# Attention-first order of the input projections in a two-layer hybrid trunk

### Which function is being tuned?

```python
for l in range(2):
    h = rmsnorm(res, norm_mix_g[l])
    u, dq, dk, dv, fq, fk, fv, fg = split(h @ w_in[l])      # 1024 -> 256, 512, 512, 512, 256, 256, 256, 4
    ssm = glu(gelu(scan(u)))                                  # 16 groups of 64 complex states, 8 tiles of 128
    p = softmax(causal(dq @ dk.T / 8))                        # two maps for each head
    diff = rmsnorm((p[0] - lam * p[1]) @ dv)
    cum = cumsum(log_sigmoid(fg + forget_b))
    fox = softmax(causal(fq @ fk.T / 8 + cum_q - cum_k)) @ fv
    res = res + concat(ssm, diff, fox) @ w_out[l]
    h = rmsnorm(res, norm_ffn_g[l])
    res = res + (swiglu(h) if l == 0 else top2_experts(h))
return rmsnorm(res)[:, 16:]
```

### What was edited?

On TensorE, u, dq and dk are projected first, then the scores of the first three units are issued. The projections of dv, fv, fg and fq/fk become fillers of steps 0 to 9; a step also holds one differential unit. In layer 0 the 8 state-space tiles run in steps 0 to 9 as well, on TensorE, VectorE and GpSimd, and GELU moves to step 10; in layer 1 they stay ahead of the units, beside dq and dk, and GELU is at step 0. Three steps without a unit (GAP) lie between the differential and the forgetting units. The score and probability buffers take the fifth ring slot, so the weights have four. A slot is free when the last group that reads it is full in its bank; before, TensorE waited for its own last group of each chunk and then counted it.

```diff
-        s_buf = [cut(attn, 0, 2, L), cut(attn, 544, 2, L), cut(region["sinT"], 1088, 2, L)]
-        e_buf = [cut(attn, 1088, 2, L), cut(attn, 1632, 2, L), cut(region["sinT"], 544, 2, L)]
-        a_buf = cut(attn, 2176, 2, L)
-        aT_tail = cut(late, 7744, 2, 3, 64)
-        aT = cut(late, 5024, 2, 2, 2 * P)
+        s_buf, e_buf = ([cut(ring, 4 * SLOT + 544 * (3 * j + i), 2, L) for i in range(3)] for j in range(2))
+        a_buf = cut(ring, 4 * SLOT + 544 * 6, 2, L)
+        aT, aT_tail = cut(attn, 816, 2, 2, 2 * P), cut(attn, 1840, 2, 3, 64)
...
-        SLOTS = [0, 1, 2, 3, 4, 0, 1, 2] * DEPTH
+        SLOTS = [0, 1, 2, 3, 0, 3, 1, 2] * DEPTH
...
-            eng.wait_ge(chunk_used, max(i for i in range(before) if slot_of(i) == slot) + 1)
+            take(eng, last_group[max(i for i in range(before) if slot_of(i) == slot)])
...
-            for name, lo, hi in (("u", 0, 256), ("fvg", 2304, 2564), ("dq", 256, 768), ("dk", 768, 1280),
-                                 ("dv", 1280, 1792), ("fqk", 1792, 2304)):
+            for name, lo, hi in (("u", 0, 256), ("dq", 256, 768), ("dk", 768, 1280), ("dv", 1280, 1792),
+                                 ("fvg", 2304, 2564), ("fqk", 1792, 2304)):
...
-        EARLY = (15, 13)
+        GAP = 3
+        STEPS = len(UNITS) + GAP + 2
+        FILLERS = {0: ("dv0",), 1: ("dv1",), 2: ("dv2",), 3: ("fv0",), 4: ("fv1",), 5: ("fv2",), 6: ("fg0",),
+                   7: ("fqk0",), 8: ("fqk1",), 9: ("fqk2", "fqk3")}
+        FORGET_AT = 7
+        GELU_AT = (10, 0)
+        def at(s):
+            if 0 <= s < KIND_UNITS:
+                return s
+            if KIND_UNITS + GAP <= s < len(UNITS) + GAP:
+                return s - GAP
+            return None
...
             def mixer_inputs(l, n):
...
+                for m in range(2):
+                    features(l, n, "u", m, m == 0)
+                for j in range(2 * DH):
+                    features(l, n, ("dq", "dk")[j // DH], j % DH)
+                    if l:
+                        if j == 0:
+                            ssm_weights(l)
+                        tile_of_states(l, j)
+                if l == 0:
+                    ssm_weights(l)
+                scores(l, 0)
+                scores(l, 1)
+                if l:
+                    tile_of_states(l, NST)
+                    tile_of_states(l, NST + 1)
+                scores(l, 2)
...
+            def attention(l, n):
+                for s in range(STEPS):
+                    if l == 0 and s < NST + 2:
+                        tile_of_states(l, s)
+                    for key in FILLERS.get(s, ()):
+                        filler(l, n, key)
+                    if s >= 0 and at(s + 3) is not None:
+                        scores(l, at(s + 3))
+                    if heads_last_at(s - 1):
+                        values(l, at(s - 1))
+                    if heads_last_at(s - 2) and UNITS[at(s - 2)][0] == "d":
+                        head_norm(l, at(s - 2))
+                    if at(s) is not None:
+                        turn_probs(l, at(s))
+                    if s == GELU_AT[l] + 2:
                         glu(l)
...
-                        if t:
-                            pe.wait_ge(bank_full[groups[name][0]], groups[name][1] + 1)
-                            pe.sem_inc(chunk_used, 1)
+                        last_group[where[f"out{l}{half}"]] = name
...
+                if l:
+                    for i in range(NST):
+                        if i not in VECTOR_TURNS:
+                            rotate(i)
                 for u in range(KIND_UNITS):
                     unit_probs(l, u)
+                    if l == 0 and u < NST and u not in VECTOR_TURNS:
+                        rotate(u)
...
+                for s in range(STEPS):
+                    if at(s + 2) is not None:
+                        unit_scores(l, at(s + 2))
+                    if at(s + 1) is not None:
+                        unit_probs(l, at(s + 1))
+                    if l == 0 and s < NST:
+                        ssm_scan(l, s)
+                    if s == GELU_AT[l]:
+                        gelu(l)
+                    if s == GELU_AT[l] + 1:
                         gelu_end(l)
+                    if s == FORGET_AT:
+                        forget_gate(l)
+                    if s == FORGET_AT + 1:
+                        decay(l)
+                    if heads_last_at(s - 3) and UNITS[at(s - 3)][0] == "d":
+                        head_norm(l, UNITS[at(s - 3)][1])
+                    if s - GELU_AT[l] in (3, 4):
+                        glu(l, s - GELU_AT[l] - 3)
```

More of the change, by code:

```diff
@@ L108, in build @@
         xtok = cut(late, 0, 3, D)
-        s_buf = [cut(attn, 0, 2, L), cut(attn, 544, 2, L), cut(region["sinT"], 1088, 2, L)]
-        e_buf = [cut(attn, 1088, 2, L), cut(attn, 1632, 2, L), cut(region["sinT"], 544, 2, L)]
-        a_buf = cut(attn, 2176, 2, L)
-        aT_tail = cut(late, 7744, 2, 3, 64)
-        aT = cut(late, 5024, 2, 2, 2 * P)
+        s_buf, e_buf = ([cut(ring, 4 * SLOT + 544 * (3 * j + i), 2, L) for i in range(3)] for j in range(2))
+        a_buf = cut(ring, 4 * SLOT + 544 * 6, 2, L)
+        aT, aT_tail = cut(attn, 816, 2, 2, 2 * P), cut(attn, 1840, 2, 3, 64)
         o_buf_t, sq_o_t, rs_t = sb("o_buf", 2 * L), sb("o_square", 2 * L), sb("rstd", L)
-        t_dve2, t_pool2 = cut(late, 7744, L), sq_o_t[:, 0:L]
+        t_dve2, t_pool2 = cut(late, 7744, L), cut(attn, 2224, L)
         rs0_t = sb("rstd_first", L)
@@ L204, in build @@
         dslot_full = [ctx.enter_context(nc.semaphore(f"dense_slot_full{s}")) for s in range(DRAW)]
-        slot_full = [ctx.enter_context(nc.semaphore(f"slot_full{s}")) for s in range(RING)]
-        chunk_used = ctx.enter_context(nc.semaphore("chunk_used"))
+        slot_full = [ctx.enter_context(nc.semaphore(f"slot_full{s}")) for s in range(RING - 1)]
         mslot_full = [ctx.enter_context(nc.semaphore(f"expert_slot_full{s}")) for s in range(MRING)]
@@ L272, in build, with first_use @@
         where = {c[0]: i for i, c in enumerate(chunks)}
+        last_group = {}
+        def first_use(i):
+            return not any(slot_of(c) == slot_of(i) for c in range(FIRST_PART * (i // FIRST_PART), i))
         def chunk_ready(pe, name):
@@ L334, in build, with heads_last_at @@
         N_CLEAR = 2 * BLOCKS - NE + 1
-        EARLY = (15, 13)
-        POOL_PHASES = 6
+        GAP = 3
[4 more added lines that the diff above has]
+        GELU_AT = (10, 0)
+        POOL_PHASES = 6
+        def at(s):
[4 more added lines that the diff above has]
+            return None
+        def heads_last_at(s):
+            return at(s) is not None and heads_last(at(s))
         VECTOR_TURNS = (2, 5)
@@ L353, in turned_states @@
                 eng.wait_ge(ev("x_pool"), before_layer(l, "x_pool") + i + 1 - sum(j < i for j in VECTOR_TURNS))
-        GLU_AT = 2
-        SSM_AT = [{6: 0, 7: 1, 8: 2, 9: 3, 10: 4, 11: 5, 12: 6, 13: 7},
-                  {0: 0, 1: 1, 3: 2, 4: 3, 6: 4, 7: 5, 9: 6, 10: 7}]
         def phase_tile(engine, step, i, tmp):
@@ L402, in mm @@
                 return nc.tensor.matmul(o, lhsT, rhs, start=start, stop=stop)
-            def done_with_chunk(ins):
-                ins.then_inc(chunk_used, 1)
             def transposed_params():
@@ L475, in ssm_out @@
                 ins.then_inc(ev("y_done"), 1)
-            def mixer_inputs(l, n):
[L478 to L485, removed]
-                            pe.sem_inc(chunk_used, 1)
[L487 to L498, removed]
-                            pe.wait_ge(bank_full[groups[name][0]], groups[name][1] + 1)
-                            pe.sem_inc(chunk_used, 1)
-                    steps.append(f)
-                w = chunk_ready(pe, f"u{l}")
-                for m in range(2):
[L505 to L533, removed]
@@ new lines, in features, with tokens @@
+            def features(l, n, cname, i, rhs_ready=False):
+                w = chunk_ready(pe, f"{cname}{l}")
+                lo, m = (256, FH) if cname == "fvg" else (P * i, P)
+                key = "fg" if cname == "fvg" else cname
+                project(n, f"z{l}{key}{i}", w, lo, m, rhs_ready)
+                last_group[where[f"{cname}{l}"]] = f"z{l}{key}{i}"
+            def tokens(l, cname, key, cols, t):
+                w = chunk_ready(pe, f"{cname}{l}")
+                q0, qn = TT[t]
+                name = f"z{l}{key}{t}"
+                b = open_group(pe, name)
+                for k in range(KD):
+                    ins = mm(b[0:qn, 0:cols], hT[:, k, q0:q0 + qn], w[:, k, 0:cols], k == 0, k == KD - 1)
+                close_group(ins, name)
+                last_group[where[f"{cname}{l}"]] = name
@@ new lines, in tile_of_states @@
+            def tile_of_states(l, i):
+                if i < NST:
+                    ssm_in(l, i)
+                if i >= 2:
+                    ssm_out(l, i - 2)
+            def mixer_inputs(l, n):
+                for m in range(2):
```

(130 more changed lines are left out.)

### What did one profiled run look like?

How to read it: one execution, slowest core, us unless ns; L and a number is a source line. 1 busy time by engine, 2 the same in 40 slices (tenths; PEclk the granted TensorE clock), 3 DMA queues, 4 the chain that set the end, 5 groups by cost and what they waited for, 6 DMA issues and landing times.

```text
span 1603.8 us, 21755 instructions
## 1 busy us (share of the span) xinstructions
PE 1546.9 (96%) x7530; PEld 1249.7 (78%) x7530; DVE 1227.1 (77%) x1297; ACT 973.1 (61%) x1228; POOL 203.6 (13%) x244
## 2 busy tenths in 40 slices
PE   7999989999999988999999999999999999999997
PEld 5646779999865655888888888888888888888885
DVE  5878448645556643988988988888888888888897
ACT  1314333433311433888888888888888888888785
POOL 4455000120034401600000000000000000001100
PEclk9998799999999978999999999999999999999999
DMA  8401148954441105999999999999999999999993
GB/s 279 145 0 54 28 143 257 310 178 144 166 150 53 53 27 196 371 394 382 381 393 369 378 391 365 388 393 359 387 393 352 395 394 354 395 392 357 349 393 130
DMA packets 210602, 442.61 MB, mean 276 GB/s; under 512 B 13602, under 2 KB 40808, under 8 KB 210552
## 3 DMA queue, kind: packets, MB, share of 16 engines
q1 hardware_dynamic: 203832, 427.45, 73.6%
q0 software_dynamic: 3200, 11.56, 2.1%
q10 hardware_dynamic: 3520, 2.95, 0.7%
HBM read 426.17 MB, written 15.76 MB: 276 GB/s over the span
## 4 chain that ended last, share of the span: by engine, by line
PE 89%; DVE 5%; ACT 2%; DMA 1%; issue 1%; POOL 1%; DVEq 0%; ACTq 0%; POOLq 0%
PE bank L402 87%; PE bank L819 1%; DMA weight_ring<-in_moe_w 1%; PE bank L565 0%; PE bank L783 0%; DVE weights_lo L1834 0%; DMA late_region<-in_x 0%; PE bank L749 0%; DVE late_region L364 0%; DVE hT L1493 0%; DVE rstd L1484 0%; DVE cosT L365 0%; ACT late_region L1141 0%; ACT weights_hi L1141 0%; DVE rstd L1480 0%
## 5 line engine op out<-in xcount | busy, mean ns | idle before, releaser
L1834 DVE TENSOR_TENSOR weights_lo<-weight_ring,weights_hi 128x2048 fp32r<-128x2048 f32 x338 | 772.3, 2290 | 126.3 <-ACT weights_hi L1141 126.2
L1141 ACT ACTIVATE weights_hi<-weight_ring 128x1024 fp32r<-128x1024 f32 x676 | 712.2, 1061 | 162.1 <-PE bank L402 150.1
L402 PE MATMUL bank<-weights_hi,expert_hT_hi 128*128 128x512 f32 x896 | 353.9, 395 | 2.7 <-DVE expert_hT_lo L1897 2.1
L402 PE MATMUL bank<-weights_hi,expert_hT_lo 128*128 128x512 f32 x896 | 349.7, 390 | 0.0
L402 PE MATMUL bank<-weights_lo,expert_hT_hi 128*128 128x512 f32 x896 | 349.1, 390 | 0.0
L402 PEld LDWEIGHTS bank<-weights_hi,expert_hT_hi 128*128 128x128 f32 x896 | 168.4, 188 | 37.0 <-issue 2.3
L402 PEld LDWEIGHTS bank<-weights_hi,expert_hT_lo 128*128 128x128 f32 x896 | 168.1, 188 | 35.9
L402 PEld LDWEIGHTS bank<-weights_lo,expert_hT_hi 128*128 128x128 f32 x896 | 168.4, 188 | 33.5
L402 PE MATMUL bank<-weights_hi,expert_gT_hi 128*128 128x512 f32 x448 | 175.1, 391 | 0.0
L402 PE MATMUL bank<-weights_hi,expert_gT_lo 128*128 128x512 f32 x448 | 174.5, 389 | 0.0
L402 PE MATMUL bank<-weights_lo,expert_gT_hi 128*128 128x512 f32 x448 | 174.4, 389 | 0.0
(11 more groups left out here) (325 smaller groups left out, 1644.8 us busy)
## 6 DMA issues: line engine op xcount, KB each, us to landing
weight_ring<-in_moe_w SPq DMA_DIRECT2D x336, 1024.0 KB, 8.0
weight_ring<-in_dense_w SPq DMA_DIRECT2D x32, 1024.0 KB, 7.2
weight_ring<-in_w_in SPq DMA_DIRECT2D x8, 2048.0 KB, 13.1
weight_ring<-in_w_out SPq DMA_DIRECT2D x4, 2048.0 KB, 7.7
h_slots<-attn_temps SPq DMA_DIRECT2D x12, 514.0 KB, 9.9
attn_temps<-h_slots POOLq DMA_DIRECT2D x7, 514.0 KB, 7.4
y_slots<-hT POOLq DMA_DIRECT2D x7, 512.0 KB, 5.6
y_slots<-attn_temps SPq DMA_DIRECT2D x5, 512.0 KB, 10.4
```

The costliest lines, as they stand in the source:

```text
L402: return nc.tensor.matmul(o, lhsT, rhs, start=start, stop=stop)
L1141: return nc.scalar.activation(dst, src, ACT.Copy)
L1834: v.tensor_tensor(w_lo[:, m % SPLITS, :], mslot(m), w_hi[:, m % SPLITS, :].bitcast(F32), ALU.subtract).then_inc(ev("split_lo"), 1)
```

### How fast was the old version?

| | before |
|---|---|
| time, median of 3 | 1608.35 us |
| profiled execution | 1605.31 us |
| its span | 1603.8 us |
| mean granted TensorE clock | 0.976 |
| TensorE busy | 1546.9 us (96%) |
| VectorE busy | 1227.1 us (77%) |
| ScalarE busy | 973.1 us (61%) |
| GpSimd busy | 203.6 us (13%) |
| chain that ended last | TensorE 89%, VectorE 5%, ScalarE 2% |

### What happened to the run time?

Change in run time: +1.4%.

| | before | after |
|---|---|---|
| time, median of 4 | 1607.87 us | 1628.62 us |
| ratio to before, 95% interval | | 1.0139 (1.0124 to 1.0153) |
| span of the profiled execution | 1603.8 us | 1626.5 us |
| mean granted TensorE clock | 0.976 | 0.967 |

What follows compares the result with a forecast made beforehand. TensorE was taken to bound both mixers: full while projections last, then slowed by softmax waits and a lower clock. Layer 0 +4.5 us (-5.5 + 7 + 4 - 1) and layer 1 -3 gave +1.5, about 1610 us; 8 in 10 between 1600 and 1619.

Steps and rivals of the forecast that it cites:

- +4.5 us in layer 0: Layer 0's mixer: sum of -5.5 us sparse stretch, +7 moved work, +4 stalls and -1 dropped waits.
- -3 us in layer 1: Layer 1's mixer: shorter bare stretch wins 3 us net of moved work and drains; state tiles stay ahead, GELU in front.
- Layer 0's sparse stretch: Layer 0 after projections run out, 142.87 to 179.59 us: shrinks from 36.7 to about 31 us, GELU exposed; gives 5 to 6.
- Layer 0's full stretch: Layer 0 while projections are left to issue, TensorE full: gains moved units' work and new stalls, less dropped waits.
- 7 moved: Layer 0: four or five differential units leaving the sparse stretch cost TensorE about 7 us in the full stretch.
- 4 of stalls: Layer 0's full stretch: new TensorE stalls, 4 us, from GpSimd's rotations and probabilities and VectorE's about equal work per step.
- 1 given back: Each layer: dropping TensorE's waits for its own last group gives back about 1 us.
- A unit's probabilities: Layer 0's full stretch: GpSimd must form them in each step, about 2 us by estimate, besides rotating a state tile.
- The rival: Both layers: TensorE full through differential phases, forgetting units at full clock; saves 10 us, 1598 us; faster overall given 0.33.

### Why the forecast of 1610 us missed

The forecast was slower by 1.5 us (1610 us, 1600 to 1619); measured was slower by 20.8 us (1628.6 us). The sign came out as forecast, but it says little: 1.5 us was the rest of a sum of +4.5 us in layer 0 and -3 us in layer 1, slower had a chance of 0.41, and layer 1 had the wrong sign.

**The main cause** is two holes in TensorE's work, one in each layer, with a stretch at a lower clock at each. In each, a serial piece of the state-space path on VectorE and GpSimd no longer had projections to run beside. In layer 1 the eight state tiles stand only beside dq and dk, while dv, fv, the forget gate and fq/fk wait behind them; TensorE ran dry from 501 to 510 us. In layer 0 GELU fell into the gap between the two kinds of units, behind the last projection. Moving one dv projection of layer 1 into its hole took 6.9 us off, moving two fv projections of layer 0 into its gap took 7.4 us off, and both together took 16.0 of the 20.8 us off (1612.6 us, 1.0038 of the kernel before).

**Layer 1: forecast 3 us won, measured 11.4 us lost** (148.9 to 160.3 us from the first projection to the output projection). This is the step that failed. It was said that layer 1 keeps its tiles ahead of the units and that its shorter bare stretch would win (the one behind the last projection, where the attention units run alone). The bare stretch did get shorter, from 26.4 to 21.1 us (556.3 to 582.7 before, 583.2 to 604.3 after). The full stretch ahead of it grew from 122.5 to 139.1 us, as the tiles were never priced against the shorter list of projections that they now stand beside. Before, 13 projections (fv, forget gate, dq, dk and dv0) and the scores covered them, and TensorE was 9.70 of 10 us busy at 500 to 510 us. After, eight projections (dq and dk) and the first scores do. VectorE's scans are one unbroken chain from 464.4 to 503.9 us, and TensorE has done its other work by 501.3. It then waited 7.4 us for GpSimd's rotations, and on its restart at 510.29 it worked 5.6 us at a clock of 0.50, which cost 2.8 us more. At 500 to 510 us it was busy for 2.86 us; the clock in that stretch and the next was 0.78 and 0.71. With one dv projection moved there it was 9.73 us busy at full clock, and layer 1 took 151.1 us.

**Layer 0's sparse stretch, behind its last projection: forecast 36.7 to about 31 us, measured 31.1** (158.4 to 189.5 us). Right as a number. That GELU is exposed there was right too: GELU's reciprocal stands in the chain with 3.56 us, and the projection of the GLU waited 3.8 us. What the forecast did not see is that this gap had room for work: two fv projections moved into it came back as 7.4 us.

**Layer 0's full stretch, ahead of that: forecast +10 us net (7 moved, 4 of stalls, 1 given back), measured +15.5** (its end at 158.4, not 142.9). The mechanism was named rightly: VectorE and GpSimd have about as much to do in a step as TensorE. The term of 4 us for stalls was too small, because only idle time was counted. From 30 us on, idle time grew by 4.4 us (2.7 to 7.1), mainly stops of 4.1 us at 113.7 and 2.1 us at 144. Behind these TensorE worked 8.9 and 3.2 us at a clock of 0.50, which cost another 4.5 + 1.6 = 6.1 us. So the stalls measured 10.5 us, and what is left for the moved work less the part given back is 5.0 us, against a forecast of 6. A unit's probabilities, put at about 2 us on GpSimd, took 3.3 us at the stop at 144 us (142.66 to 145.96), behind a rotation of 6.1 us. With VectorE's head norm put ahead of the state scan, the wait for its bank went, but others grew, and the kernel took 1629.96 us. With four of the six operations of the rotations left out, the stop at 144 us went, and the output projection came only 4.4 us sooner (one execution). So the supply of tiles is a part of it; what sets the rest of the stop at 113.7 us stays open.

**The rest of the sum.** TensorE's waits for its own last group, 1.5 us up to 240 us and 0.9 us from 400 to 660 us before, are gone, as forecast. The weights have one slot less, but TensorE's only wait for a transfer in either trace is that for the input (7.2 us in both). The output projection of layer 0 took 33.4 us, as before (33.6).

**The rival, 10 us saved with TensorE full through the differential phases and the forgetting units at full clock,** did not come: TensorE stopped in both differential phases, and with the forgetting units under way the clock was 0.50 at 180 to 190 us.

**Left over.** With both moves the kernel is still 5.1 us above the one before by the medians (1612.60 against 1607.49 us; ratio 1.0038, 1.0022 to 1.0054). Their profiled spans are 6.8 us apart: 1.9 us ahead of layer 1, 2.1 us in layer 1's mixer, 0.9 us from there to the experts, and 1.9 us behind the start of the experts, whose first 72 matmul records took 18.2 us instead of 16.6. Why they start at a lower clock was not tried.

### What carries over to other kernels?

When work is moved from ahead of a phase to between its steps, list for each phase what is left to cover every serial piece on the other engines, the ones that did not move above all: here the loss in layer 1 came from tiles that stayed while their cover was taken away. Put a long serial piece (a reciprocal of 3.56 us) beside dense TensorE work, and keep projections that nothing needs yet for such gaps. Price a stop of TensorE with its clock: here a stop of 4.1 us was followed by 8.9 us of work at half clock, 4.5 us lost. With four of the six operations of the rotations left out the same stop lasted 2.0 us, and the clock of the two 10 us stretches around it was the same, 0.83 and 0.66, so the idle time alone does not give the price.

### What did the runs show of the hardware?

In this stretch VectorE's operations on two SBUF operands took 1.6 to 2.3 times as long while GpSimd was rotating a tile, and those that read a PSUM bank kept their time. The timeline of after, VectorE, one tile scanned with GpSimd idle and the next with it busy (start, us, operation):

```profile
479.39 0.44 DVE L1610 TENSOR_TENSOR late_region<-late_region 128x272 f32<-128x272 f32 x1
...
480.22 0.72 DVE L1613 TENSOR_TENSOR_SCAN late_region<-small,late_region 128x272 f32<-128x272 f32 x1
...
482.10 0.43 DVE L1605 TENSOR_TENSOR late_region<-bank,sinT 128x272 f32<-128x272 f32 x1
...
483.33 1.01 DVE L1610 TENSOR_TENSOR late_region<-late_region 128x272 f32<-128x272 f32 x1
...
485.29 1.17 DVE L1613 TENSOR_TENSOR_SCAN late_region<-small,late_region 128x272 f32<-128x272 f32 x1
```

and GpSimd in the same stretch:

```profile
481.84 0.76 POOL L1027 TENSOR_TENSOR late_region<-late_region,cosT 128x272 f32<-128x272 f32 x1 [7.01 <-DVE late_region L1614]
...
483.27 0.77 POOL L1029 TENSOR_TENSOR late_region<-late_region,sinT 128x272 f32<-128x272 f32 x1
483.99 0.97 POOL L1030 TENSOR_TENSOR attn_temps<-late_region,cosT 128x272 f32<-128x272 f32 x1
```

The subtraction on two SBUF tiles took 0.44 us alone and 1.01 us beside GpSimd; the scan 0.72 and 1.17 us; the multiplication with a bank as input 0.43 us even with GpSimd at work. The first scan of a tile of layer 1 took 0.78 us on average over the eight tiles before, and 1.04 us over seven of them after, where the tiles follow one another without a pause. The Trainium skill, "SBUF — State Buffer", section "SBUF: two separate sides", says that VectorE and GpSimd take turns on one pair of SBUF ports, locked for a whole instruction, and that VectorE needs it for an operation with two SBUF inputs while GpSimd's operation reads SBUF, as the rotation's do; the trace agrees, with 0.44 against 1.01 us and the unchanged 0.43 us.
